# Two-layer streaming encoder on 8 cores: weight layouts, the start of GpSimd's queue, the residual's loads and layer two's first steps

## Chip, cores, metric

The kernel runs on all 8 cores of one Trainium2 chip. Each core works on one of the eight streams alone, with no exchange between cores. The time is the device time of the slowest core in microseconds (us), the median of several runs. Below, PE is TensorE, DVE is VectorE, ACT is ScalarE, POOL is GpSimd, and SP is SyncE, which here only issues DMAs.

## What is computed

One inference step of an encoder with two layers, for 4096 prompt tokens of one stream per core and 32 decode tokens, of width 1024. Each layer adds to x the normed output of its branch:

```python
for layer in range(DEPTH):
    if layer % 2 == 0:
        yp, pp, kp, vp = even_mixer(rmsnorm(xp, norm_pre[layer]), *wts)
    else:
        yp, cp, np_, mp = odd_mixer(rmsnorm(xp, norm_pre[layer]), *wts, ...)
    xp = xp + rmsnorm(yp, norm_post[layer])
...
def even_mixer(h, w_in, w_mix, scale, table, w_out, ...):
    proj = h @ w_in
    u, q, k, v, g_pool, g_att = jnp.split(proj, ...)
    pool_out = multi_scale_pool(u, ...)          # trailing means of 2, 4, 8, 16 tokens, minus the token, w_mix
    att = band_attention_prompt(q, k, v, table)  # own chunk of 64 and the 8 before it, bias by distance
    mixed = jnp.concatenate([pool_out * jax.nn.silu(g_pool), att * jax.nn.silu(g_att)], axis=-1)
    return mixed @ w_out, ...
```

Layer two is an mLSTM mixer (4 heads, matrix memory, chunkwise), with projections q, k, v, o, z and eight gate columns. Weights come in f32 and are used as bf16.

## The kernel before

Everything is written by hand. `plan` makes one global list of steps (layer, step); for each engine a function per layer (`pool0`, `sp0`, `pool1`, ...) turns every step into that engine's instructions. So each engine has one queue, worked off strictly in order, with semaphores between the engines. Where a step stands in the list decides what stands behind what on each engine.

Layer one works on 8 blocks of 512 tokens. A round r (−1 to 7) holds the attention of block r as 20 groups (`qk` on PE, `ex` as exp on ACT at L934, times E on DVE at L1160, `pv` on PE at L783, `norm` with att at L1046), and between them the dense items of `round_items(r)`: the gate ga of block r, the output projection of block r−1, the projections V, k, u, q, gp of block r+1 (PE, L706 and L714), the pool mixer `mix`, and the preparation of block r+2: `ld` (load of x, a tile of 128 tokens, into xr), `sq` (sum of squares on ACT, L885, 1/rms on POOL), `h` (scale on ACT, L890), `hT` (transpose by DMA, issued by SP, L1337).

The output projection of a tile g of 128 tokens is `outs_of`: the load `xq` of the same tile of x (SP, L1384), two halves `out` (PE, L721), the squares on ACT and `post` on POOL; then DVE forms ysb (L1071) and adds x in place, xq <- ysb, prs, xq (L1079), and SP stores xq to x1d (L1388), which layer two reads. xq has two buffers, so the load of tile g waits until tile g−2 is stored. Tiles j = 0 to 3 of a block are called the first to the fourth here. The attention's att and the gated mixer's mixedT (L1144) stand in DVE's queue behind these adds; SP transposes att into mixedT (L1348).

At the start POOL issues the loads of all six groups of columns of layer one's input weights (tile W, L1253: from f32 in DRAM to bf16), of wmix, of the output weights w0out (L1258, one load), and two loads into Wg, the gate columns of layer two (L1262, L1263). DVE then scales the weights by the norm's gain (L1104) before PE uses them. In rounds 0 to 5 POOL also issues 8 `wc` pieces each, which convert layer two's weights from f32 to bf16 in DRAM (w1b, L1281).

In the last round the decode tokens go through layer one as well (steps `s_...`; gate ga with tanh at L967 and gaS at L1183), and two steps `("second",)` call the generator `l1_order`, which puts layer two's preparation into the list: the first call `ld` 0 and 1 (x1d into xr, SP, L1997) and `prepare` 0 and 1 (`sq` on ACT L1649, `h` on ACT L1656, the next `ld`), the second `prepare` 2. Then `wl` loads layer two's weights k and q (POOL, L1306). Layer two runs over 32 chunks of 128 tokens and the decode tokens.

Of the kernel before, what the change touches and what calls it, by code (L numbers as in the profile page):

```python
# [136 lines left out]
W0_COL = {"u": 0, "q": 512, "k": 1024, "V": 1536, "gp": 2048, "ga": 2560}  # L137
W0_AT = {"V": (0, 0), "k": (0, 512), "u": (1, 0), "q": (1, 512), "gp": (2, 0), "ga": (2, 512)}
# [16 lines left out]
def plan(banks):  # L155
# [117 lines left out]
    first(0)  # L273
    first(1)
    step("wu", "V")
# [3 lines left out]
    first(3)  # L279
    while items:  # L280
        dense(items.pop(0))
# [88 lines left out]
def l1_order(banks, order):  # L370
# [86 lines left out]
    prepare(0)  # L457
    prepare(1)
    yield
    prepare(2)  # L460
# [70 lines left out]
def build_nc(marks):  # L531
# [16 lines left out]
    w0in = din("w0in", [128, 8, 3072])  # L548
# [7 lines left out]
    w1in = din("w1in", [128, 8, 5128])  # L556
    w1out = din("w1out", [128, 8, D])
# [18 lines left out]
    with ExitStack() as st:  # L576
# [54 lines left out]
        def layer0():  # L631
# [54 lines left out]
            def w_of(kind):  # L686
                kind = {"kt": "k", "ut": "u"}.get(kind, kind)
                return S["d_wout"].at(0) if kind == "out" else S["v_w"].at(kind)
# [521 lines left out]
            def pool0(e, q):  # L1210
# [38 lines left out]

                e.memset(nhalf[:], -0.5).then_inc(*S["g_set"].tick("nhalf"))  # L1250
                for kind in ("V", "k", "u", "q", "gp", "ga"):
                    co = W0_COL[kind]
                    e.dma_start(out=w0(kind), in_=w0in[:, :, co:co + 512]).then_inc(*S["d_w" + kind].tick(0))  # L1253
                    if kind == "V":
                        e.memset(uT[:, :, 0:16], 0.0).then_inc(*S["g_set"].tick("uT"))
                        e.memset(Vr[:, :, :, 64:65], 2.0).then_inc(*S["g_set"].tick("twos"))
                e.dma_start(out=wmixb[:], in_=wmix).then_inc(*S["d_wmix"].tick(0))
                e.dma_start(out=W[:, 3], in_=w0out).then_inc(*S["d_wout"].tick(0))  # L1258
                e.memset(Wg[:], 0.0).then_inc(*S["g_set"].tick("Wg0"))
                e.memset(ones4[:], 1.0).then_inc(*S["g_set"].tick("ones4"))  # L1260
                q.wait_ge(*S["g_set"].now())
                e.dma_start(out=Wg[:, :, 0:4], in_=w1in[:, :, 5124:5128]).then_inc(*S["d_w1g"].tick(0))  # L1262
                e.dma_start(out=Wg[:, :, 32:36], in_=w1in[:, :, 5120:5124]).then_inc(*S["d_w1g"].tick(1))  # L1263
                def step(s):
# [13 lines left out]
                    elif kind == "wc":  # L1278
                        what, kc = s[1:]
                        src = w1out[:, kc, :] if what == "out" else w1in[:, kc, W1_COL[what]:W1_COL[what] + 1024]  # L1280
                        e.dma_start(out=w1b[:, W1_KINDS.index(what), kc, :], in_=src).then_inc(*S["d_w1c"].tick(what, kc))  # L1281
# [169 lines left out]
        def layer1(S0, S):  # L1451
# [295 lines left out]
            def dve1(e, q):  # L1747

                def step(s):
# [9 lines left out]
                    elif kind == "init":  # L1759
# [3 lines left out]
                        q.wait_ge(*S0["d_w1g"].at(1))  # L1763
# [433 lines left out]
```

## Time and profile before

| what | us |
|---|---|
| median of 3 runs | 1679.14 |
| lowest and highest | 1678.98, 1787.43 |
| the profiled execution's own time | 1685.96 |
| its span on core 4, the slowest | 1684.4 |
| spans of the eight cores | 1668.2 to 1684.4 |
| PE busy in the span | 1460.5 (87%) |
| DVE, ACT, POOL busy | 939.7, 829.7, 291.3 |

The profile is one execution, shown on its slowest core. Busy time is the sum of an engine's instructions; a row of the timeline has its start, its length, the engine and line, what it writes and reads, and in brackets how long the engine had stood idle and whose end released it. In the windows "(x37)" is the number of instructions; the granted clock is a share of 2.4 GHz, DMA share the mean busy share of the 16 DMA engines.

### The profile page before, as it was taken

How to read it: one execution, taken by the hardware profiler on the slowest of the kernel's cores; microseconds unless marked ns; L12 is line 12 of the kernel's file. 1: busy time of each engine (PE TensorE's matmuls, PEld its weight loads, DVE VectorE, ACT ScalarE, POOL GpSimd, SP SyncE). 2: the span in 40 equal slices, each digit the busy share in tenths (PEclk: the TensorE clock that was granted, in tenths of full speed). 3: DMA queues.
4: the chain of work that ended last, by engine and by line, in shares of the span. 5: the costliest groups of instructions: out<-in, count | busy, mean ns of one | idle time of the engine just before them, and what ended most of it. 6: DMA issues, size and time to landing. Idle time of an engine off the chain costs nothing.

```text
span 1684.4 us, 32136 instructions; the slowest of 8 cores (1668.2 to 1684.4 us)
## 1 busy us (share of the span) xinstructions
PE 1460.5 (87%) x10021; PEld 778.6 (46%) x10167; DVE 939.7 (56%) x2165; ACT 829.7 (49%) x1403; POOL 291.3 (17%) x546
## 2 busy tenths in 40 slices
PE   4668888888888899565989999999999999999983
PEld 2223434444444444242545555556555565555541
DVE  2445545455555546355566666756667666666652
ACT  2245454655565655433545455545555455454432
POOL 2203131313131303121011111111111111100100
PEclk9889999999999999778999999999999999999996
DMA  9946547364646446567333343343353443332232
GB/s 185 161 74 98 151 71 168 76 163 81 161 85 157 79 157 88 163 223 237 80 78 88 102 95 97 87 101 90 81 113 76 95 113 75 74 77 57 57 90 71
DMA packets 207735, 184.37 MB, mean 109 GB/s; under 512 B 162829, under 2 KB 174245, under 8 KB 206674
## 3 DMA queue, kind: packets, MB, share of 16 engines
q1 hardware_dynamic: 186498, 147.55, 34.0%
q0 software_dynamic: 21072, 34.75, 12.4%
q8 instruction: 86, 1.41, 0.4%
q14 instruction: 79, 0.65, 0.2%
HBM read 128.71 MB, written 50.79 MB: 107 GB/s over the span
## 4 chain that ended last, share of the span: by engine, by line
PE 62%; DMA 13%; DVE 10%; issue 7%; ACT 5%; SPq 1%; POOL 1%; another core or an unknown queue 1%; DVEq 0%; ACTq 0%; POOLq 0%
PE pD L1539 25%; PE pD L706 9%; PE pD L1518 6%; DMA xq<-xp 6%; PE pD L1549 6%; PE pD L714 3%; PE pD L721 3%; DMA W<-w0in 2%; PE pN L1594 2%; DVE tA L1025 2%; PE pS L1581 2%; DMA mixedT<-att 2%; PE pS L769 2%; PE pN L783 1%; ACT ex L934 1%
## 5 line engine op out<-in xcount | busy, mean ns | idle before, releaser
L1539 PE MATMUL pD<-W,hTa 128*128 128x512 bf16 (+1 forms) x1113 | 266.0, 386 | 2.4 <-issue 0.5
L706 PE MATMUL pD<-W 128*128 128x512 bf16 x1000 | 246.7, 397 | 15.0 <-DVE W L1104 11.2
L1539 PE MATMUL pD<-W,hTb 128*128 128x512 bf16 x927 | 226.2, 391 | 1.7
L934 ACT ACTIVATE ex<-pS 128x1024 bf16<-128x1024 f32 (+3 forms) x156 | 154.1, 988 | 75.5 <-PE pS L769 72.9
L1160 DVE TENSOR_TENSOR ex<-ex,E 128x512 bf16<-128x512 bf16 (+2 forms) x156 | 74.8, 480 | 206.3 <-ACT ex L934 205.8
L1539 PEld LDWEIGHTS pD<-W,hTa 128*128 128x128 bf16 (+1 forms) x1152 | 112.4, 99 | 126.6 <-issue 11.6
L706 PEld LDWEIGHTS pD<-W 128*128 128x128 bf16 x1024 | 99.1, 101 | 139.5 <-issue 41.4
L1539 PEld LDWEIGHTS pD<-W,hTb 128*128 128x128 bf16 x960 | 94.6, 100 | 104.9 <-issue 10.1
L714 PE MATMUL pD<-W 128*128 128x512 bf16 x522 | 131.0, 395 | 10.7 <-DMA W<-h 5.7
L1549 PE MATMUL pD<-W,outT 128*128 128x512 bf16 (+1 forms) x526 | 130.3, 393 | 10.6 <-DMA outT<-outm 6.2
L1911 DVE SCALAR_TENSOR_TENSOR Cf<-Cf,gsb,pN 128x257 f32<-128x257 f32 x256 | 111.9, 479 | 42.5 <-PE pN L1594 41.6
L721 PE MATMUL pD<-W,mixedT 128*128 128x512 bf16 x493 | 120.6, 391 | 14.4 <-DMA mixedT<-att 8.4
L1968 POOL TENSOR_TENSOR ln<-ln,nhalf 128x2 f32<-128x2 f32 (+1 forms) x66 | 46.0, 697 | 488.2 <-DVE ln L1889 488.2
L783 PE MATMUL pN<-Vr,ex 128*128 128x65 bf16 x1200 | 66.1, 200 | 55.2 <-DVE att L1046 49.5
L1728 ACT ACTIVATE junk<-pD 128x512 bf16<-128x512 f32 (+1 forms) x66 | 39.2, 593 | 151.1 <-PE pD L1549 150.4
L783 PEld LDWEIGHTS pN<-Vr,ex 128*128 128x128 bf16 x1200 | 59.4, 102 | 98.3 <-issue 69.2
L714 PEld LDWEIGHTS pD<-W 128*128 128x128 bf16 x544 | 50.7, 101 | 74.9 <-issue 26.1
L1549 PEld LDWEIGHTS pD<-W,outT 128*128 128x128 bf16 (+1 forms) x528 | 52.7, 100 | 70.2 <-issue 18.4
L1707 ACT ACTIVATE Cb<-Cf,gsb 128x514 bf16<-128x514 f32 x128 | 85.0, 717 | 0.0
L1718 ACT ACTIVATE hc<-pS,ln 128x256 f32<-128x256 f32 (+1 forms) x132 | 67.1, 560 | 34.9 <-DVE ln L1895 34.9
L721 PEld LDWEIGHTS pD<-W,mixedT 128*128 128x128 bf16 x512 | 48.1, 100 | 75.7 <-issue 26.8
L1838 DVE TENSOR_TENSOR wv<-pD,gsb 128x512 bf16<-128x512 f32 (+1 forms) x66 | 45.7, 692 | 64.3 <-PE pD L1539 64.3
(203 smaller groups left out, 2238.2 us busy)
## 6 DMA issues: line engine op xcount, KB each, us to landing
xr<-xp SPq DMA_DIRECT2D x32, 512.0 KB, 5.8
xq<-xp SPq DMA_DIRECT2D x32, 512.0 KB, 5.8
x1d<-xq SPq DMA_DIRECT2D x32, 512.0 KB, 3.4
xr<-x1d SPq DMA_DIRECT2D x32, 512.0 KB, 4.5
xq<-x1d SPq DMA_DIRECT2D x32, 512.0 KB, 4.9
yp<-xq SPq DMA_DIRECT2D x32, 512.0 KB, 2.6
W<-w1b POOLq DMA_DIRECT2D x6, 2048.0 KB, 14.7
w1b<-w1in POOLq DMA_DIRECT2D x40, 256.0 KB, 5.3
```

What stands on the lines that cost most here:

```text
L706: i = e.matmul(out=out, lhsT=w[:, kc, c * 128:(c + 1) * 128], rhs=rhs[:, kc, :], start=kc == 0, stop=kc == 7)
L714: i = e.matmul(out=bank(key)[0:nt, :], lhsT=lhs[:, kc, :], rhs=w[:, kc, :], start=kc == 0, stop=kc == 7)
L721: i = e.matmul(out=bank(key)[0:nt, :], lhsT=chunk(kc), rhs=W[:, 3, kc, hf * 512:(hf + 1) * 512], start=kc == 0, stop=kc == 7)
L783: t = e.matmul(out=pN[:, hh, i * 65:(i + 1) * 65], lhsT=ex[:, b, hh, i * 128:(i + 1) * 128], rhs=Vr[:, blk, 2 * hp + hh, :], start=j == 0 ...
L934: e.activation(out=ex[:, b, :, c0:512], in_=pS[:, :, c0:512], func=AF.Exp, scale=0.125).then_inc(*S["a_exp"].tick(s[1:]))
L1160: e.tensor_tensor(out=x, in0=x, in1=t, op=ALU.mult).then_inc(*S["v_PT"].tick(s[1:]))
L1518: i = e.matmul(out=ring(s)[:, f4 * 128:f4 * 128 + nt], lhsT=w1("q")[:, kc, fc * 128:(fc + 1) * 128], rhs=hT1(c)[:, kc, 0:nt], start=kc == ...
L1539: i = e.matmul(out=ring(s)[0:nt, :], lhsT=hT1(c)[:, kc, 0:nt], rhs=w[:, kc, :], start=kc == 0, stop=kc == 7)
L1549: i = e.matmul(out=ring(s)[0:nt, :], lhsT=outT[:, kc, 0:nt], rhs=w[:, kc, :], start=kc == 0, stop=kc == 7)
L1707: e.activation(out=Cb[:, sl2(c), hh, :, :], in_=CF(c)[:, hh, :, :], func=AF.Copy, scale=gsb[:, par(tile_of(c)), k:k + 1]).then_inc(*S["a_C ...
L1718: i = e.activation(out=hc[0:nt, hh * 256:(hh + 1) * 256], in_=pS[0:nt, b, 0:256], func=AF.Identity, scale=ln[0:nt, 3, hh:hh + 1], bias=ln[ ...
L1911: e.scalar_tensor_tensor(out=CF(c)[:, hh, cc, :], in0=CF(c)[:, hh, cc, :], scalar=gsb[:, par(tile_of(c)), k:k + 1], in1=pN[:, cc, 0:257], ...
```

## The change

1. **Layouts in DRAM.** `w0in` was [128, 8, 3072], with a group of columns as a slice; now it is [6, 128, 8, 512], a group contiguous per partition. `w1in` [128, 8, 5128] and `w1out` become one [6, 128, 8, 1024]; layer two's gate columns come padded with zeros as `w1g` [128, 8, 36], loaded into Wg by one load in place of a memset and two loads. The tiles in SBUF are the same.
2. **GpSimd's start.** Only V and k are issued at once. u and q follow after the first tile's 1/rms, gp and ga after the second's, wmix and Wg after the fourth's. w0out is loaded in eight pieces (`wo`) in round 0, and the pieces of w1b move from rounds 0 to 5 to rounds 1 to 6. The output projection waits for the eighth piece.
3. **The residual's x.** `xq` of the first two tiles of a block is requested at the end of the round before its output projection, ahead of that round's last attention transpose in SP's queue; for the last block all four stay where they were in the list.
4. **Layer two's preparation.** What two calls of the generator put into the list is now seven: the loads 0 and 1; sq 0; h 0 and load 2; sq 1; h 1 and load 3; sq 2; h 2 and load 4. They stand between the decode tokens' steps and the output projection.

```diff
 def plan(banks):
-    pieces = [("call", ("wc", kind, kc)) for kind in W1_KINDS for kc in range(8)]
+    pieces = [("call", ("wo", kc)) for kc in range(8)] + [("call", ("wc", kind, kc)) for kind in W1_KINDS for kc in range(8)]
     def outs_of(m, j):
-        return [("call", ("xq", 4 * m + j)), ("out", 4 * m + j, 0), ("out", 4 * m + j, 1)] if m >= 0 else []
+        first = [("call", ("xq", 4 * m + j))] if j >= 2 or m == NMT - 1 else []
+        return first + [("out", 4 * m + j, 0), ("out", 4 * m + j, 1)] if m >= 0 else []
...
         if r == NMT - 1:
-            items += [("s_cpool",), ("s_feat", "u"), ("call", ("s_pool",))] + outs_of(r - 1, 0) + outs_of(r - 1, 1)
-            items += [("s_feat", "q"), ("s_feat", "k")] + outs_of(r - 1, 2) + outs_of(r - 1, 3) + [("s_feat", "gp"), ("second",), ("second",)]
-            items += [("s_tok", kind) for kind in ("ga", "ut", "kt", "V")]
+            go = [("second",)]
+            items += [("s_cpool",), ("s_feat", "u"), ("call", ("s_pool",))] + go + outs_of(r - 1, 0) + [("s_feat", "q")] + go + outs_of(r - 1, 1)
+            items += [("s_feat", "k")] + outs_of(r - 1, 2) + [("s_feat", "gp")] + outs_of(r - 1, 3) + go
+            items += [("s_tok", "ga")] + go + [("s_tok", "ut")] + go + [("s_tok", "kt")] + go + [("s_tok", "V")] + go
...
-        if 0 <= r < 6:
+        items.append(("call", ("xq", 4 * r), ("xq", 4 * r + 1)) if r >= 0 else ("call",))
+        if 0 <= r < 7:
             n = len(items)
             for i in range(8):
                 items.insert(n - (n * i) // 8, pieces[8 * r + 7 - i])
...
     first(0)
+    step("w0", "u")
+    step("w0", "q")
     first(1)
+    step("w0", "gp")
+    step("w0", "ga")
     step("wu", "V")
...
     first(3)
+    step("w0r")
...
 def pool0(...):
-                e.dma_start(out=W[:, 3], in_=w0out).then_inc(*S["d_wout"].tick(0))
-                e.dma_start(out=Wg[:, :, 0:4], in_=w1in[:, :, 5124:5128]).then_inc(*S["d_w1g"].tick(0))
-                e.dma_start(out=Wg[:, :, 32:36], in_=w1in[:, :, 5120:5124]).then_inc(*S["d_w1g"].tick(1))
+                    elif kind == "wo":
+                        kc = s[1]
+                        e.dma_start(out=W[:, 3, kc], in_=w0out[:, kc]).then_inc(*S["d_wout"].tick(kc))
```

How this moves the queues is seen in three places. A name before "<-" is the tile written, W5 is the name that the tiles hT and uT go by; "x2" means two in a row.

POOL at the start, before: all loads stand ahead of the first tile's 1/rms (ms, rs).

```order
L1250 MEMSET nhalf 128x1
L1253 DMA W<-w0in 128x8x512
L1255 MEMSET W5 128x4x16
L1256 MEMSET Vr 128x96
L1253 DMA W<-w0in 128x8x512 x5
L1257 DMA wmixb<-wmix 128x512
L1258 DMA W<-w0out 128x8192
L1259 MEMSET Wg 128x288
L1260 MEMSET ones4 4x128
L1262 DMA Wg<-w1in 128x8x4
L1263 DMA Wg<-w1in 128x8x4
L1235 TENSOR_SCALAR ms<-ms 128x1
```

And now:

```order
L1273 MEMSET nhalf 128x1
L1271 DMA W<-w0in 128x8x512 x2
L1276 MEMSET W5 128x4x16
L1277 MEMSET Vr 128x96
L1255 TENSOR_SCALAR ms<-ms 128x1
L1257 TENSOR_TENSOR rs<-ms,nhalf 128x1
L1271 DMA W<-w0in 128x8x512 x2
L1255 TENSOR_SCALAR ms<-ms 128x1
L1257 TENSOR_TENSOR rs<-ms,nhalf 128x1
L1271 DMA W<-w0in 128x8x512 x2
```

Behind these rows stand the next tiles' ms and rs, then wmix and the one load of Wg; the load of w0out is gone from here.

SP at the end of a round of layer one and the start of the next, before: two loads of x, the last att transpose, two hT, and the loads of xq between the loads of x.

```order
L1319 DMA xr<-xp 128x1024 x2
L1348 DMA_TRANSPOSE mixedT<-att 128x4x128
L1337 DMA_TRANSPOSE W5<-h 128x8x128 x2
L1384 DMA xq<-xp 128x1024
L1319 DMA xr<-xp 128x1024
L1337 DMA_TRANSPOSE W5<-h 128x8x128
L1384 DMA xq<-xp 128x1024
L1388 DMA x1d<-xq 128x1024
```

And now:

```order
L1343 DMA xr<-xp 128x1024 x2
L1408 DMA xq<-xp 128x1024 x2
L1372 DMA_TRANSPOSE mixedT<-att 128x4x128
L1361 DMA_TRANSPOSE W5<-h 128x8x128 x2
L1343 DMA xr<-xp 128x1024
L1361 DMA_TRANSPOSE W5<-h 128x8x128
L1412 DMA x1d<-xq 128x1024
L1343 DMA xr<-xp 128x1024
```

The two loads of xq stand ahead of the round's last att transpose (mixedT <- att); the third and fourth tile's loads come later, as before.

ACT in the last round, around the tanh of the decode tokens' gate (L967 before, L987 now, tA <- pD 32x512), before:

```order
L934 ACTIVATE ex<-pS 128x1024
L962 ACTIVATE tg<-pD 128x128
L1649 ACTIVATE junk,ms<-xr 128x1024
L1656 ACTIVATE h<-xr,rs 128x1024
L1649 ACTIVATE junk,ms<-xr 128x1024
L1656 ACTIVATE h<-xr,rs 128x1024
L1649 ACTIVATE junk,ms<-xr 128x1024
L1656 ACTIVATE h<-xr,rs 128x1024
L967 ACTIVATE tA<-pD 32x512
L934 ACTIVATE ex<-pS 128x1024
```

And now:

```order
L954 ACTIVATE ex<-pS 128x1024
L1680 ACTIVATE h<-xr,rs 128x1024
L987 ACTIVATE tA<-pD 32x512
L954 ACTIVATE ex<-pS 128x1024
L1673 ACTIVATE junk,ms<-xr 128x1024
L875 COPY tA<-pD 32x512
L1003 ACTIVATE tB<-pS 128x2x2x128
L1004 ACTIVATE tB<-pS 32x2x2x32
L954 ACTIVATE ex<-pS 128x1024
L1680 ACTIVATE h<-xr,rs 128x1024
L875 COPY tA<-pD 32x512
```

The three pairs of squares (junk) and scaling (h) for layer two's first tiles no longer stand together ahead of the tanh: the first square stands earlier, among the output projection's squares; the others stand behind it, between the decode tokens' steps.

## Rows read from the trace of the kernel before

**Rows 1.** Windows: stretch, length, busy PE PEld DVE ACT POOL, clock, DMA share, GB/s

```profile
80.00:100.00 20.00, 8.25 (x37) 3.29 (x35) 7.46 (x13) 10.23 (x21) 4.02 (x8) 0.74 0.46 50
660.00:700.00 40.00, 27.99 (x313) 15.42 (x315) 17.18 (x33) 20.67 (x39) 6.54 (x20) 0.93 0.80 166
700.00:740.00 40.00, 20.79 (x203) 11.07 (x204) 17.68 (x40) 14.86 (x20) 3.97 (x9) 0.59 0.73 231
1000.00:1400.00 400.00, 388.09 (x2801) 226.57 (x2834) 258.07 (x701) 213.50 (x383) 49.82 (x110) 0.98 0.39 94
```

**Rows 2.** DMA, 0 to 45 us: queue, packets, MB, share; one issue

```profile
q0 software_dynamic: 3664, 3.70, 64.3%
...
W<-w0out POOLq DMA_DIRECT2D x1, 2048.0 KB, 79.0
```

**Rows 3.** Chain of waits: start, length (us), what

```profile
69.49 16.08 DMA xr<-xp
...
656.61 6.34 DMA mixedT<-att
```

**Rows 4.** DMA issues (section 6): count, KB each, median us to landing

```profile
xr<-xp SPq DMA_DIRECT2D x32, 512.0 KB, 5.8
...
w1b<-w1in POOLq DMA_DIRECT2D x40, 256.0 KB, 5.3
```

**Rows 5.** Timeline, 44 to 96 us, all engines: start, length, instruction, idle before

```profile
61.69 16.37 PE L706 MATMUL pD<-W 128*128 128x512 bf16 x63 [6.49 <-DVE W L1104]
...
85.71 1.06 ACT L885 ACTIVATE junk<-xr 128x1024 bf16<-128x1024 f32 x1 [10.41 <-DMA xr<-xp]
...
93.14 0.29 PE L769 MATMUL pS<-qT,kR 64*128 64x128 bf16 x2 [11.21 <-ACT ex L934]
```

**Rows 6.** Waits of DVE, 120 to 600 us: total, times, longest

```profile
DVE xq L1079 <- DMA xq<-xp: 46.0, 17, 4.8
```

**Rows 7.** Timeline, 345 to 370 and 394 to 414 us, all engines

```profile
349.78 1.29 DVE L1079 SCALAR_TENSOR_TENSOR xq<-ysb,prs,xq 128x1024 f32<-128x1024 f32 x1 [2.20 <-DMA xq<-xp]
...
352.20 0.40 PE L783 MATMUL pN<-Vr,ex 128*128 128x65 bf16 x8 [1.29 <-DVE att L1046]
...
354.01 1.27 SPq L1384 DMA_DIRECT2D xq<-xp  x1
...
367.08 1.28 DVE L1079 SCALAR_TENSOR_TENSOR xq<-ysb,prs,xq 128x1024 f32<-128x1024 f32 x1 [3.88 <-DMA xq<-xp]
...
369.17 0.38 PE L753 MATMUL pD<-pooledT,wmixb 128*128 128x512 bf16 x1 [2.77 <-DVE mixedT L1144]
...
396.93 3.63 SPq L1319 DMA_DIRECT2D xr<-xp  x2
...
412.17 1.20 SPq L1348 DMA_TRANSPOSE mixedT<-att  x1
```

**Rows 8.** Waits of PE, 120 to 600 us

```profile
PE pD L753 <- DVE mixedT L1144: 12.9, 5, 3.4
```

**Rows 9.** Timeline of the passage, 684 to 722 us, all engines

```profile
687.20 1.25 SPq L1997 DMA_DIRECT2D xr<-x1d  x2
...
692.26 1.06 ACT L1649 ACTIVATE junk<-xr 128x1024 bf16<-128x1024 f32 x1 [5.62 <-DMA xr<-x1d]
...
704.40 0.57 ACT L967 ACTIVATE tA<-pD 32x512 f32<-32x512 f32 x1
...
705.08 0.68 DVE L1183 SCALAR_TENSOR_TENSOR gaS<-tA,pD 32x512 bf16<-32x512 f32 x1 [16.40 <-ACT tA L967]
...
708.08 0.60 PE L783 MATMUL pN<-Vr,ex 128*128 128x65 bf16 x8 [17.55 <-DVE att L1046]
...
717.21 2.23 POOL L1306 DMA_DIRECT2D W<-w1b  x4 [12.76 <-PE pD L714]
```

**Rows 10.** Timeline of round 0, 150 to 166 us, all engines

```profile
154.79 1.16 POOL L1281 DMA_DIRECT2D w1b<-w1in  x2
...
163.67 2.72 PE L721 MATMUL pD<-W,mixedT 128*128 128x512 bf16 x6 [3.97 <-DMA mixedT<-att]
```

More of the change, by code:

```diff
@@ L456, in l1_order @@
     put(("ld", 1))
-    prepare(0)
-    prepare(1)
     yield
-    prepare(2)
+    put(("sq", 0))
+    yield
+    put(("h", 0))
+    put(("ld", 2))
+    yield
+    put(("sq", 1))
+    yield
+    put(("h", 1))
+    put(("ld", 3))
+    yield
+    put(("sq", 2))
+    yield
+    put(("h", 2))
+    put(("ld", 4))
     yield
@@ L555, in build_nc @@
     c1 = din("c1", [128, 137])
-    w1in = din("w1in", [128, 8, 5128])
-    w1out = din("w1out", [128, 8, D])
+    w1in = din("w1in", [6, 128, 8, 1024])
+    w1g = din("w1g", [128, 8, 36])
     yp = dout("yp", [T, D])
@@ L687, in w_of @@
                 kind = {"kt": "k", "ut": "u"}.get(kind, kind)
-                return S["d_wout"].at(0) if kind == "out" else S["v_w"].at(kind)
+                return S["d_wout"].at(7) if kind == "out" else S["v_w"].at(kind)
             def ring3(key, n):
@@ L1279, in step @@
                         what, kc = s[1:]
-                        src = w1out[:, kc, :] if what == "out" else w1in[:, kc, W1_COL[what]:W1_COL[what] + 1024]
-                        e.dma_start(out=w1b[:, W1_KINDS.index(what), kc, :], in_=src).then_inc(*S["d_w1c"].tick(what, kc))
+                        n = W1_KINDS.index(what)
+                        e.dma_start(out=w1b[:, n, kc, :], in_=w1in[n, :, kc, :]).then_inc(*S["d_w1c"].tick(what, kc))
+                    elif kind == "w0":
+                        load0(s[1])
+                    elif kind == "w0r":
+                        e.dma_start(out=wmixb[:], in_=wmix).then_inc(*S["d_wmix"].tick(0))
+                        e.dma_start(out=Wg[:], in_=w1g).then_inc(*S["d_w1g"].tick(0))
+                        e.memset(ones4[:], 1.0).then_inc(*S["g_set"].tick("ones4"))
+                    elif kind == "wo":
+                        kc = s[1]
+                        e.dma_start(out=W[:, 3, kc], in_=w0out[:, kc]).then_inc(*S["d_wout"].tick(kc))
                     elif kind == "s_x":
@@ L2161 @@
     c1[:, 128:136] = f(mlstm_norm)[0].reshape(8, 128).T
+    w1g = np.zeros((128, 8, 36), np.float32)
+    w1g[:, :, 0:4] = _relayout_w(np.ascontiguousarray(f(w_in_odd)[0][:, 5124:5128]))
+    w1g[:, :, 32:36] = _relayout_w(np.ascontiguousarray(f(w_in_odd)[0][:, 5120:5124]))
     c1[0:4, 136] = f(b_gate_odd)[0][4:8]
@@ L2165 @@
         "gpost": np.ascontiguousarray(np.broadcast_to(f(norm_post)[None], (128, 2, D))),
-        "w0in": _relayout_w(f(w_in_even)[0]), "w0out": _relayout_w(f(w_out_even)[0]),
+        "w0in": np.ascontiguousarray(np.stack([_relayout_w(np.ascontiguousarray(f(w_in_even)[0][:, W0_COL[k]:W0_COL[k] + 512])) for k in W0_KINDS])),
+        "w0out": _relayout_w(f(w_out_even)[0]),
         "wmix": np.ascontiguousarray(f(w_pool_mix)[0].transpose(1, 0, 2)),
@@ L2172 @@
         "c1": c1,
-        "w1in": _relayout_w(f(w_in_odd)[0]), "w1out": _relayout_w(f(w_out_odd)[0]),
+        "w1in": np.ascontiguousarray(np.stack([_relayout_w(np.ascontiguousarray(x)) for x in [
+            f(w_in_odd)[0][:, W1_COL[k]:W1_COL[k] + 1024] for k in W1_KINDS[:5]] + [f(w_out_odd)[0]]])),
+        "w1g": w1g,
     }
```

21 lines of the change are left out of this document (9 added, 12 removed).

## The prediction

> **What bounds the kernel now.** First the busy time of each engine by stage [rows 1]. In layer two's steady stretch (1000 to 1400 us) PE is busy 388.09 of 400 us at a granted clock of 0.98: there is little to win, and the change doesn't touch its order. Where the change works PE is not the limit all the time: 8.25 of 20 us at 80 to 100, 27.99 of 40 at 660 to 700, 20.79 of 40 at 700 to 740, the last at a clock of 0.59. So I read three places for what PE waits for: the start, the repeating round of layer one, and the passage between the layers.
>
> At the start the DMA engines are the limit: q0, the queue of the weights, holds 64.3% of 16 engines' first 45 us with 3664 packets, and the load of w0out, issued in the first 10 us, lands 79.0 us after its issue [rows 2]. Behind this stands a load of x: issued at 69.49, it takes 16.08 us [rows 3], where the median of such a load is 5.8 us [rows 4]. ACT stands still 10.41 us for it, and as ACT's queue is in order, the exponentials behind it are late too: PE waits 11.21 us for ex and goes on at 93.14 [rows 5].
>
> In a round DVE adds x to the normed output (L1079) and waits for the load of x: 46.0 us in 17 waits, up to 4.8 us [rows 6]. In the round at 330 to 412 us the second, third and fourth tile wait in turn; the second's wait, 2.20 us, and the fourth's, 3.88, stand in [rows 7]. Behind these adds in DVE's queue stand the attention's att and the pool mixer's mixedT. PE waits 1.29 us for att and 2.77 us for mixedT [rows 7]; for mixedT it is 12.9 us in 5 waits, one in each of rounds 1 to 5 [rows 8].
>
> At the passage the loads of x1d go out at 687.20 in SP's queue; ACT waits 5.62 us, then squares and scales three tiles in a row, and the tanh of the decode tokens' gate comes at 704.40. DVE has waited 16.40 us for it, PE 17.55 us; only then, at 717.21, are layer two's first weights read [rows 9].
>
> **The change, part by part.** The sum is made against the profiled execution, 1685.96 us, with a span of 1684.4, so 1.56 us lie around it. The median of the runs shown is 1679.14, 6.82 less; I take the same off at the end.
>
> *Start.* The 2 MB load of w0out leaves the start (it becomes eight pieces in round 0), the two loads of Wg (by the code 2 × 128 × 8 runs of four elements) become one, and u, q, gp and ga are issued a few steps later on POOL, still while V and k occupy the engines. The x load at 69.49 waits for its buffer, so its issue stays; with the queue in front of it shorter it should land 5.8 to 8 us after issue instead of 16.08, that is 8 to 10 us earlier. PE's wait of 11.21 falls to about 2: **−9 us**. Bounds: 0, if gp and ga alone keep the engines as full as now until 85 us, and −11.2, the whole wait. The issue of six loads costs POOL as much as before, only later; it lies beside ACT's squares, which POOL waits for anyway.
>
> *w0out in pieces.* The price is that out's first matmul could wait for the last piece. By the order the eighth stands where now the second of the two pieces of w1b at 154.79 stands [rows 10]; such a load takes 5.3 us [rows 4], so it lands near 161. Out's first matmul comes at 163.67, after 3.97 us for att's transpose [rows 10]: **0**, with some 3 us to spare. Without that cover it costs what the piece is late, up to 5.3 us once. The 48 pieces of w1b move one round later and end in round 6, ahead of their first reader at 717.21 by most of a round. On batching there is a rule against this part. The Trainium skill, "DMA: Bandwidth & Descriptors", section "Bandwidth", asks for DMAs of at least 1 MiB for three quarters of the peak rate. By that rule w0out's pieces of 256 KB move more slowly than the one load of 2 MB, and the sum would be a few us worse if all eight were waited for; by the rows they go one by one beside matmuls, and only the last has a reader near.
>
> *Contiguous weights.* Only the source becomes contiguous. The tile W keeps its layout, 512 elements in bf16 per row. The 3.70 MB of q0 in 3664 packets are 1010 B each [rows 2], one such row of the destination: I expect as many packets of the same size, and **0**. Bounds: 0 to −11 (two waits for scaled weights, the larger 6.49 us [rows 5], the earlier smaller).
>
> *x one round earlier.* xq of the first two tiles is requested ahead of the last attention transpose of the round before. For the first tile nothing waits now; the second's 2.20 us goes, and all behind it in DVE comes that much sooner. The third and fourth stay: their loads (the third's goes out at 354.01 [rows 7]) come in turn behind the transpose, the adds and the stores that free their buffers, so that chain only starts earlier, by 2.20 us. The 1.29 us of PE for att goes, and mixedT comes up to 0.9 us sooner to a PE that is 1.29 us ahead; with what is regained of the clock behind such a stop I take the whole shift, 2.2 to 2.7 us a round (2.7 is the mean of the 17 waits [rows 6]): 5 × 2.4 = **−12 us**. Bounds: 0, if the third tile's load takes all back, and −19.4, if PE's waits of this kind all go: 12.9 for mixedT [rows 8] and five like the 1.29 for att, 6.5. New on SP's queue are two loads ahead of the last att transpose. In the round shown the two loads before them in the queue go from 396.93 on, and the last transpose at 412.17 [rows 7], so they can go some 11 us before att is there, and at 5.8 us each they should land first: 0 (bounds 0 to 2 × 5.8 a round, rival C).
>
> *Layer two's preparation in seven steps.* ACT's three pairs of square and scale, 1.06 to 1.2 us each, some 7 us, go between decode steps and lie beside out's matmuls; the loads of x1d go out right behind the last att transpose (656.61 [rows 3]) instead of at 687.20, so nobody waits for them. The gate's tanh then comes when its matmuls are done, which is when DVE began to wait: 705.08 − 16.40 = 688.7. So 16 of PE's 17.55 us go. Behind the stop PE ran at 0.59: of 708.08 to 717.21, 9.1 us, the part 1 − 0.59/0.93 (0.93 is the clock of the stretch before) is 3.3 us: I take 3. Together **−19 us**. What is late next is the decode tokens' own chain of ACT and DVE, some 1.5 us. Bounds: −6, if only ACT's block goes and something else holds tanh; −26, if all of the wait goes and the whole stretch of 700 to 740 runs at 0.93: 17.55 + 20.79 × 0.37 = 25.2.
>
> Sum: −9 − 12 − 19 = −40. 1685.96 − 40 = 1646; less 6.8 it is **1639 us** for the median.
>
> **Rivals.**
> *A. The layout pays too.* If contiguous reads shorten the weight loads, the waits of the start for u and q, 6.49 us and the smaller one before it, go as well: about 10 more, 1629 us. For it: the loads hold the engines at the start. Against it: the packets are as long as the destination's rows, and these stay. By the Trainium skill, "DMA: Bandwidth & Descriptors", section "Why a DMA increments its semaphore by 16 and not by 1", one descriptor moves one contiguous run of the last dimension; the trace's 1010 B agree with that for the destination's rows.
>
> *B. Part of the gain is given back.* The third and fourth tile's loads form a chain of transpose, load, add, store, load; a stop can move from the second tile to them. The x load at the start may stay slow behind gp and ga, and the passage may meet a next wait. With the start at 4, the rounds at 3 and the passage at 10, the gain is 17: 1662 us. For it: the loads of tiles three and four are already what DVE waits longest for. Against it: in the passage the blocked engine is plainly ACT.
>
> *C. The early loads delay the last transpose.* Slower than before. SP's loads of xq stand ahead of the last att transpose, and PE's first out waits for just that transpose (3.97 us [rows 10]). If the transpose waited until both loads are through, it would cost 2 × 5.8 = 11.6 us at the end of each of seven rounds, 81.2, less 40: +41, 1720 us. It decides from 40/7 = 5.7 us a round (from (40 + 33.6)/7 = 10.5 it is slower by over 2%). For it: one queue and the same engines. Against it: those 11 us.
>
> **How the numbers follow.** Forecast (gain 28 to 52) 0.58; A 0.13; B (gain 6 to 28) 0.24; C 0.05. 2% of 1679, 33.6 us, is about what a measurement of this kernel can tell from no change. So faster means below 1645.6: four fifths of the forecast's 0.58 (0.47) and A: 0.60. Within 2% are the rest of the forecast, B and a little of C: 0.36. Slower: 0.04. The range reaches a little into A and through half of B: 1614 to 1663. The likeliest case's own range is 1627 to 1651.
>
> **What would show it.** Right: PE's wait for ex near 93 us falls below 4 us and the x load near 69 takes under 9; DVE's second tile doesn't wait, the third and fourth still do, with rounds 2 to 3 us shorter; W's loads of w1b come near 699 less what was won before them, and PE has no stop over 3 us before them. Wrong: packets of q0 that are fewer or larger and shorter waits for u and q (A); an att transpose that takes over 8 us at the end of a round (C); waits of the third and fourth tile that grow by what the second lost (B); PE waiting for w0out.

## The result, and the profile after

| | before | changed |
|---|---|---|
| time, us | 1679.14 (median of the runs shown ahead) | 1647.07 (4 runs, 1640.61 to 1647.99) |
| ratio, 95% interval | | 0.9835 [0.981, 0.986] |
| the profiled execution's own time | 1685.96 | 1646.97 |
| its span, slowest core | 1684.4 | 1645.4 |

By the ratio the kernel became 1.65% faster, some 28 us (the two medians are 32 us apart). That is within 2%, but no change at all lies outside the interval. The forecast was 1639 us and a gain of 40 us. The time lies in the range; the gain over 2% that was held likeliest did not come. In some executions half of the chip's cores or more ran long at a lower clock; ratios and intervals leave these out, while a time given as measured is the median of all. Between the two profiled executions the difference is 39.0 us, almost the forecast sum, and this agreement misleads: the experiments show why.

What answers to the rows of before, first the windows (same columns), moved to where the same work now stands: the start 13 us earlier, the passage some 40 us.

```profile
67.00:87.00 20.00, 15.07 (x75) 6.38 (x73) 10.84 (x23) 11.59 (x23) 3.72 (x8) 0.97 0.32 52
620.00:660.00 40.00, 34.24 (x343) 17.82 (x340) 20.47 (x40) 20.99 (x38) 9.59 (x22) 0.91 0.87 158
660.00:700.00 40.00, 27.93 (x252) 14.03 (x249) 21.05 (x47) 19.35 (x27) 4.94 (x11) 0.70 0.91 279
1000.00:1400.00 400.00, 389.80 (x2873) 227.48 (x2872) 259.29 (x700) 216.11 (x385) 48.87 (x108) 0.98 0.37 94
```

Against [rows 1] PE is busy 15.07 instead of 8.25 of 20 us at the start, 34.24 instead of 27.99 and 27.93 instead of 20.79 of 40 us at the passage; layer two's steady part is the same.

The start, in the timeline of all engines (start, length, instruction, idle before):

```profile
8.10 0.22 POOL L1255 TENSOR_SCALAR ms<-ms 128x1 f32<-128x1 f32 x1 [3.85 <-ACT junk L905]
...
10.43 1.01 PE L766 MATMUL pD<-identb,h 128*128 128x128 bf16 x8 [10.43 <-ACT h L910]
...
65.37 8.39 PE L726 MATMUL pD<-W 128*128 128x512 bf16 x32 [5.91 <-DVE W L1124]
...
79.79 0.23 PE L789 MATMUL pS<-qT,kR 64*128 64x128 bf16 x2 [2.14 <-ACT ex L954]
```

PE's wait for ex is 2.14 us instead of 11.21 [rows 5], as forecast. The load of x behind it lands 7.2 us after its issue instead of 16.08 [rows 3], as forecast too, though its issue didn't stay at 69.49 but came at 57.81. PE also began sooner, and that I had not seen. In before the first 1/rms stood behind all of POOL's issues and its first matmul came at 13.58:

```profile
10.29 0.88 POOL L1263 DMA_DIRECT2D Wg<-w1in  x1
11.24 0.22 POOL L1235 TENSOR_SCALAR ms<-ms 128x1 f32<-128x1 f32 x1
...
13.58 1.01 PE L746 MATMUL pD<-identb,h 128*128 128x128 bf16 x8 [13.58 <-ACT h L890]
```

The waits from 120 to 600 us (engine, line, what for: total, times, longest), DVE's and PE's, against [rows 6, 8]:

```profile
DVE xq L1099 <- DMA xq<-xp: 12.7, 9, 3.5
```

```profile
PE pN L803 <- DVE att L1066: 20.9, 5, 4.2
PE pD L741 <- DMA mixedT<-att: 8.7, 5, 3.8
PE pD L773 <- DVE mixedT L1164: 3.7, 5, 2.1
```

DVE waits 12.7 instead of 46.0 us for x, PE 3.7 instead of 12.9 us for mixedT; what is left for att is the five pooled sums.

Out's first matmul and the last piece of w0out (the timeline of round 0, against [rows 10]):

```profile
140.11 0.63 POOL L1305 DMA_DIRECT2D W<-w0out  x1
...
148.68 2.31 PE L741 MATMUL pD<-W,mixedT 128*128 128x512 bf16 x8 [3.78 <-DMA mixedT<-att]
```

No wait for w0out: the matmul follows 8.6 us after the issue and still waits for the transpose.

The passage, against [rows 9]:

```profile
625.87 1.13 SPq L2021 DMA_DIRECT2D xr<-x1d  x2
...
634.13 3.04 PE L741 MATMUL pD<-W,mixedT 128*128 128x512 bf16 x8 [3.55 <-DMA mixedT<-att]
...
642.43 1.05 ACT L1673 ACTIVATE junk<-xr 128x1024 bf16<-128x1024 f32 x1
...
662.59 0.57 ACT L987 ACTIVATE tA<-pD 32x512 f32<-32x512 f32 x1
663.27 0.68 DVE L1203 SCALAR_TENSOR_TENSOR gaS<-tA,pD 32x512 bf16<-32x512 f32 x1 [1.08 <-ACT tA L987]
...
673.98 2.23 POOL L1330 DMA_DIRECT2D W<-w1b  x4 [0.20 <-issue]
```

DVE waits 1.08 us for the tanh instead of 16.40, and layer two's first weights are read at 673.98 instead of 717.21. New is the wait at 634.13: round 7's first out waits 3.55 us for att's transpose, where before it was 0.58.

For comparisons of stages a single core of a single execution turned out too little. The next table has, for several kernels that are described below, the median over the eight cores of each stage's length in the trace: until the first matmul of out in round 1; from there to that of round 6; to that of round 7; to layer two's first weight load; to its first state update (L1911, now L1935); the rest.

| execution | start | rounds 1 to 5 | round 6 | passage | first chunk | rest |
|---|---|---|---|---|---|---|
| before | 161.6 | 410.4 | 84.8 | 53.9 | 93.9 | 867.9 |
| before, again | 157.9 | 404.4 | 85.1 | 53.9 | 92.4 | 868.5 |
| changed | 147.6 | 394.3 | 88.2 | 37.4 | 94.2 | 868.5 |
| changed, again | 147.8 | 391.6 | 87.2 | 39.7 | 96.8 | 866.3 |
| changed, third | 148.7 | 392.7 | 87.6 | 37.8 | 96.3 | 868.7 |
| xq alone | 161.2 | 389.2 | 88.3 | 55.7 | 91.9 | 866.1 |
| preparation alone | 160.3 | 404.4 | 85.4 | 37.3 | 97.2 | 867.8 |
| POOL alone | 150.4 | 403.3 | 88.6 | 55.2 | 94.0 | 868.6 |
| layouts alone | 152.1 | 400.7 | 85.5 | 53.9 | 98.2 | 867.0 |
| w0in alone | 154.1 | 409.7 | 84.8 | 54.5 | 91.8 | 867.7 |
| both parts of the start | 149.2 | 404.5 | 88.3 | 54.0 | 93.7 | 869.0 |

Means of the two executions of before and the three of the changed kernel: start −11.7, rounds 1 to 5 −14.5, round 6 +2.7, passage −15.6, first chunk +2.6, rest −0.4: together −37 us.

### The profile page after: what moved, and what is told of

It reads as the page before. It is cut to its first block, busy times and chain, and to the rows that moved or that the text cites. A ratio compares the mean times of both kernels' runs of the same rounds, so it can differ in the third digit from the quotient of the medians.

```text
span 1645.4 us, 32286 instructions; the slowest of 8 cores (1622.8 to 1645.4 us)
## 1 busy us (share of the span) xinstructions
PE 1470.9 (89%) x10167; PEld 778.2 (47%) x10167; DVE 940.2 (57%) x2165; ACT 829.5 (50%) x1403; POOL 292.5 (18%) x551
## 4 chain that ended last, share of the span: by engine, by line
PE 70%; DMA 9%; DVE 9%; issue 5%; ACT 5%; POOL 0%; SPq 0%; DVEq 0%; ACTq 0%; POOLq 0%
PE pD L1563 25%; PE pD L726 11%; PE pD L1542 7%; PE pD L741 6%; PE pD L1573 6%; PE pD L734 4%; DMA mixedT<-att 4%; PE pN L1618 2%; PE pS L789 2%; DVE tA L1045 2%; DMA W<-w0in 2%; PE pS L1605 2%; PE pN L803 2%; DMA x1d<-xq 1%; DMA W<-h 1%
## 5 line engine op out<-in xcount | busy, mean ns | idle before, releaser
L1563 PE MATMUL pD<-W,hTa 128*128 128x512 bf16 (+1 forms) x1152 | 274.1, 389 | 0.5 <-DVE ysb L1091 0.5
L726 PE MATMUL pD<-W 128*128 128x512 bf16 x1024 | 247.1, 394 | 11.6 <-DVE W L1124 11.6
L1563 PE MATMUL pD<-W,hTb 128*128 128x512 bf16 x960 | 230.4, 390 | 0.0
L741 PE MATMUL pD<-W,mixedT 128*128 128x512 bf16 x512 | 127.4, 401 | 21.0 <-DMA mixedT<-att 15.5
L1935 DVE SCALAR_TENSOR_TENSOR Cf<-Cf,gsb,pN 128x257 f32<-128x257 f32 x256 | 111.9, 478 | 42.7 <-PE pN L1618 41.7
L1573 PEld LDWEIGHTS pD<-W,outT 128*128 128x128 bf16 (+1 forms) x528 | 52.7, 100 | 70.5 <-issue 18.9
L1699 ACT ACTIVATE to<-pD 128x512 f32<-128x512 f32 (+1 forms) x66 | 39.4, 597 | 89.7 <-PE pD L1563 85.2
```

The lines of the kernel that those rows point to most:

```text
L726: i = e.matmul(out=out, lhsT=w[:, kc, c * 128:(c + 1) * 128], rhs=rhs[:, kc, :], start=kc == 0, stop=kc == 7)
L741: i = e.matmul(out=bank(key)[0:nt, :], lhsT=chunk(kc), rhs=W[:, 3, kc, hf * 512:(hf + 1) * 512], start=kc == 0, stop=kc == 7)
L1563: i = e.matmul(out=ring(s)[0:nt, :], lhsT=hT1(c)[:, kc, 0:nt], rhs=w[:, kc, :], start=kc == 0, stop=kc == 7)
L1573: i = e.matmul(out=ring(s)[0:nt, :], lhsT=outT[:, kc, 0:nt], rhs=w[:, kc, :], start=kc == 0, stop=kc == 7)
L1935: e.scalar_tensor_tensor(out=CF(c)[:, hh, cc, :], in0=CF(c)[:, hh, cc, :], scalar=gsb[:, par(tile_of(c)), k:k + 1], in1=pN[:, cc, 0:257], ...
```

## The experiments

**One part at a time.** Four kernels, each the kernel before with one part of the change.

*xq alone:*

```diff
-        return [("call", ("xq", 4 * m + j)), ("out", 4 * m + j, 0), ("out", 4 * m + j, 1)] if m >= 0 else []
+        first = [("call", ("xq", 4 * m + j))] if j >= 2 or m == NMT - 1 else []
+        return first + [("out", 4 * m + j, 0), ("out", 4 * m + j, 1)] if m >= 0 else []
...
+        items.append(("call", ("xq", 4 * r), ("xq", 4 * r + 1)) if r >= 0 else ("call",))
```

> The kernel before with the early requests of xq alone. My theory (the rounds' gain is this part's, and part of it is lost at the start of the last round to other parts): 14 to 19 us faster, the first matmul of out in round 7 some 17 us nearer to that of round 1 than before; PE's waits for mixedT fall from 12.9 us in 5 to under 5. Rival B (the stop moves to the third and fourth tile): under 5 us faster, waits for mixedT stay above 10 us. Rival C (the transpose of att is late by the loads): slower, its wait at the start of a round grows by 3 us or more.

Measured 1664.99 us, ratio 0.994 [0.9915, 0.9966], some 10 us: less than expected, more than rival B's 5. Rounds 1 to 5 are 18 us shorter than the mean of before's two executions, 3 us are lost in round 6 and near 2 in the passage. PE's waits for mixedT are below 5 us, so rival B's stop at the third tile didn't come. Round 6 shows rival C in small. Core 4 at the end of that round, in the timeline:

```profile
629.15 1.10 SPq L1386 DMA_DIRECT2D xq<-xp  x2
631.92 1.40 SPq L1350 DMA_TRANSPOSE mixedT<-att  x1
...
642.11 2.80 PE L723 MATMUL pD<-W,mixedT 128*128 128x512 bf16 x7 [3.97 <-DMA mixedT<-att]
```

Here the loads go out only 2.8 us ahead of the transpose (in the changed kernel's trace it is 11.5 to 12.3 us at the end of rounds 0 to 5, and 2.8 at the end of round 6), and the out matmul behind it waits 3.97 us. In before the loads of xq stood behind the transpose and the wait was 0.58:

```profile
656.61 1.21 SPq L1348 DMA_TRANSPOSE mixedT<-att  x1
657.92 0.53 SPq L1384 DMA_DIRECT2D xq<-xp  x1
...
663.41 0.81 PE L721 MATMUL pD<-W,mixedT 128*128 128x512 bf16 x3 [0.58 <-DMA mixedT<-att]
```

*Preparation alone:* the two calls of the generator become seven, as in the diff of the change.

> The kernel before with layer two's preparation in seven steps alone. My theory as forecast: 19 us faster, PE's wait of 17.55 us gone and nothing of it back. Rival (part is given back, as the loads of x1d now meet the loads of the decode tokens' caches and the last att transpose): 10 to 15 us faster, with the wait for mixedT<-att at the start of round 7 grown from 0.58 to about 3 us. No effect on the time up to 630 us by either.

Measured 1661.24 us, ratio 0.9921 [0.9891, 0.9952], some 13 us. The gain in the passage is there, 16.6 us, and DVE no longer waits for the tanh:

```profile
679.92 0.57 ACT L979 ACTIVATE tA<-pD 32x512 f32<-32x512 f32 x1
680.60 0.68 DVE L1195 SCALAR_TENSOR_TENSOR gaS<-tA,pD 32x512 bf16<-32x512 f32 x1 [1.08 <-ACT tA L979]
```

The rival's size is right and its place wrong. The wait at the start of round 7 did not grow (the median over the cores of PE's gap there is 0.4 us, before 0.5 and 0.6). About 4 us come back later, in layer two's first chunk (97.2 against 92.4 and 93.9). There DVE waits for the decode tokens' and the last block's x, and ddg, which layer two's first chunk needs, is late behind it. Of core 4's waits from 690 to 810 us, first DVE's, then PE's:

```profile
DVE xq L1091 <- DMA xq<-xs: 6.2, 1, 6.2
DVE xq L1091 <- DMA xq<-xp: 5.9, 2, 3.5
```

```profile
PE pD L1571 <- DVE ddg L1825: 9.6, 1, 9.6
```

This chain was there before too, and no shorter on core 4 (8.3 and 7.6 us for x, 8.4 for ddg). On some cores of most executions it is short. In the fifteen traces other than those of the last three kernels below, the first chunk takes 95 to 103 us on 68 cores, and there the wait for the decode tokens' x (xs) is 4.9 us or more and that for ddg 6.9 or more; on the other 52 cores it takes 89 to 95 us, with at most 3.4 and 5.2. With the preparation in seven steps 43 of 64 cores are on the long side, with the old preparation 25 of 56. But the layouts alone, with the old preparation, have 7 of 8, so the part is not shown to be the cause, and why a core falls on the long side is not settled.

*POOL alone:* POOL's new start, w0out in pieces, w1b a round later, with the old layouts (so the steps `load0` and `w0r` read the slices of w0in and w1in that before read).

> The kernel before with POOL's new start, w0out in eight pieces and w1b one round later, but the old layouts in DRAM. My theory (the start's gain is from the order alone: 3 us from the first 1/rms, which no longer stands behind all loads on POOL, and 9 to 12 us from the missing load of w0out): 12 to 15 us faster, first matmul of out in round 1 at 148 to 152. Rival (the layout has a share): 5 to 9 us faster, first matmul of out at 155 to 159.

Measured 1674.41 us, ratio 1.0005 [0.9979, 1.003]: no gain. In the trace the start is what the theory said, 150.4, against 161.6 and 157.9; round 6, which now has pieces of w1b, is 3.6 us longer. So some 9 us at the start leave nothing in the time. The two loads of x issued from 59 to 74 us now land after 3 to 7 us on all cores, so it is POOL's new start that frees them: with the layouts alone it is 15 to 20 us. (Which of the loads that POOL no longer issues first does it was not tried apart.) The new start has a price that the prediction put at nothing: PE waits longer for the scaled weights W. Of its waits on core 4 from 0 to 140 us, two lines of before and two of this kernel:

```profile
PE pD L706 <- DVE W L1104: 11.2, 2, 6.5
PE pD L714 <- DVE W L1104: 3.0, 1, 3.0
```

```profile
PE pD L711 <- DVE W L1109: 13.4, 3, 5.9
PE pD L719 <- DVE W L1109: 6.0, 1, 6.0
```

Over the cores the median of these waits together is 19.1 us, in the two traces of before 12.2 and 11.7, and in the three of the changed kernel 14.8 to 15.2.

*Layouts alone:*

```diff
-                    co = W0_COL[kind]
-                    e.dma_start(out=w0(kind), in_=w0in[:, :, co:co + 512])
+                    e.dma_start(out=w0(kind), in_=w0in[W0_KINDS.index(kind)])
...
-                e.dma_start(out=Wg[:, :, 0:4], in_=w1in[:, :, 5124:5128])
-                e.dma_start(out=Wg[:, :, 32:36], in_=w1in[:, :, 5120:5124])
+                e.dma_start(out=Wg[:], in_=w1g)
```

> The kernel before with the contiguous layouts alone (and one load of Wg in place of a memset and two). My theory: within 3 us of before, as the packets of the weight loads stay at some 1010 B each; DMA packets of Wg fall by about 900. Rival A: 6 to 11 us faster, with the waits for u and q at the start (4.74 and 6.49 us) shorter by half or more.

Measured 1674.19 us, ratio 1.0012 [0.9988, 1.0035]. The time says my theory, the trace half of rival A: the start is 152.1, 6 to 9.5 us shorter. But PE's waits for W, which rival A wanted shorter by half, stay: 12.1 us (median of the cores). What falls is the wait for ex, 7.8 instead of 11.5 and 10.6, and the waits for the first tiles' h, 15.7 instead of 18.9 and 18.6.

*w0in alone:* only layer one's input weights contiguous.

> The kernel before with layer one's input weights contiguous per partition, all else as before. Theory 1 (the reads of the weights are faster when contiguous): the loads of W land at a median near 39 us after issue, as with all layouts changed, where before it was 46, and the first out matmul comes near 152. Theory 2 (the one load of Wg in place of 2048 runs of four elements does it): landing at 46 and the first out matmul near 161.

A single execution, 1672.33 us. The loads' rows (section of DMA issues from 0 to 45 us: count, KB each, median us from issue to landing), first of before, then of this kernel with its queue (packets, MB, share):

```profile
W<-w0in POOLq DMA_DIRECT2D x6, 1024.0 KB, 46.1
```

```profile
q0 software_dynamic: 3950, 3.99, 64.4%
...
W<-w0in POOLq DMA_DIRECT2D x6, 1024.0 KB, 39.2
```

Theory 1 holds: the packets are as long as before (3.99 MB in 3950, 1010 B), and yet the loads land sooner. The 7 us between these two rows are those of the slowest core of each execution. Over the cores the median is 38.5 us here and 39.5 with all layouts, and 40.9 to 43.9 in six executions with the old layout and POOL's old order. The last of the six loads has landed at 62 us in the first two and at 70 to 72 in those six. The start is 154.1, so by these single executions most of what the layouts give is w0in's. The Trainium skill, "DMA: Bandwidth & Descriptors", section "Latency and other measured facts", advises to lay tiles out contiguously in DRAM, or to pad their pitch, where partitions lie a large power of two apart. In the old layout they lay 96 KB apart, no power of two, and contiguous tiles landed sooner all the same: the last of them at 62 against 70 to 72 us.

**Is the first trace of before a usual one?**

> The kernel before once more, for a second trace of it. If the first profiled execution was a slow one: the start as in the first (first out matmul at 160 to 162, median of the cores), but the rounds 1 to 7 some 5 to 10 us shorter than 496, and the middle core's span near 1663 instead of 1671.8. If it was a usual one: 496 and 1672 again.

It was a long one. The second trace has 489.2 us from round 1 to round 7 (median of the cores; the first 495.4) and a middle span of 1661.3 us; the start too was shorter than in the first, 157.9. The core that I read, core 4, was the slowest of a long execution.

**The changed kernel again, and the start's parts together.**

> The changed kernel once more, beside the kernel before on one chip. If the profiled execution of before was a typical one, the gain is the 39 us between the two profiled spans. My theory now: that execution was some 9 us slower than the usual one (in 27 runs on another chip the middle core's span of before was 1663, in the profile 1671.8), and the gain is 25 to 30 us.

Measured 1651.11 us beside 1676.53, ratio 0.9831 [0.9781, 0.9881], 28 us: as expected.

> The changed kernel with the requests of xq and layer two's preparation as before: the start's two parts (POOL's order and the layouts) together. By the profile they bring the first out matmul 14 us forward (161.6 to 147.6, median of the cores). Theory 1 (what the start gains stays): 12 to 14 us faster than before. Theory 2 (what the start gains is given back later, as the two parts alone showed 10 us sooner starts and no shorter time): 0 to 6 us faster; then the stage in which it is lost shows in the trace, by my guess the step from round 6 to round 7 (w1b's pieces now in round 6) and the passage.

Measured 1672.96 us, ratio 0.9983 [0.9962, 1.0005], some 3 us: theory 2. Round 6 is 3 us longer, as guessed, the passage is not. And a third thing shows in this trace, which no theory had: cores 0, 1, 6 and 7 ran from 80 to 220 us at a granted clock near 0.81 in steady work. Windows of core 0:

```profile
100.00:150.00 50.00, 49.24 (x249) 21.43 (x255) 26.80 (x52) 25.96 (x42) 15.64 (x22) 0.81 0.37 57
150.00:200.00 50.00, 49.24 (x289) 22.14 (x293) 25.82 (x43) 24.70 (x39) 7.08 (x18) 0.81 0.66 155
200.00:250.00 50.00, 46.40 (x274) 20.84 (x278) 23.70 (x37) 29.14 (x44) 15.66 (x23) 0.85 0.49 86
```

and of core 2:

```profile
100.00:150.00 50.00, 47.20 (x291) 21.98 (x290) 30.04 (x58) 29.28 (x48) 15.64 (x22) 1.00 0.43 85
150.00:200.00 50.00, 46.52 (x312) 22.01 (x311) 26.15 (x41) 27.61 (x44) 12.46 (x24) 0.97 0.53 133
200.00:250.00 50.00, 43.73 (x287) 20.15 (x285) 27.11 (x45) 27.20 (x43) 12.58 (x24) 0.93 0.72 147
```

Core 0 is busier and has done fewer matmuls (249 against 291 in the first window). The mean span of these four cores is 1667.8 us, of the other four 1653.6.

**What is the start worth?** The rounds' and the passage's parts without the start's, beside the changed kernel on one chip.

> The kernel before with the early requests of xq and the seven steps, without the start's two parts. Theory 1 (the start's gain is mostly eaten by pairs of cores at a clock of 0.81 and by the slowest of eight cores): within 4 us of the changed kernel, ratio to before 0.984 to 0.987, and no pair of cores at 0.81 between 100 and 200 us. Theory 2 (the start's gain stays): 8 to 12 us above the changed kernel, ratio 0.988 to 0.991.

Measured 1661.4 us, ratio 0.9884 [0.9843, 0.9925].

> The changed kernel a third time, to stand beside the others on this chip: ratio to before near 0.983. If the clock of 0.81 belongs to the sooner start, runs with a pair of cores some 0.015 below the others in mean clock appear here and not in e12_xq_prep.

Measured 1655.12 us, ratio 0.9871 [0.9846, 0.9897]. The ratios are 0.0013 apart, 2 us, which fits theory 1 (within 4 us) better than theory 2 (8 to 12), though the intervals are too wide to rule theory 2 out, and both ratios lie above what I expected of them. The other point of theory 1, no pair at the low clock without the new start, fell: cores 4 and 5 ran at 0.79 and 0.78 from 100 to 150 us in the trace of the kernel without it. It is only rarer (below).

> As e12_xq_prep, with the last early requests of xq (end of round 6) back in round 7. Theory: 2 to 3 us below e12_xq_prep, and PE's gap before round 7's first out under 1.5 us where with the early requests it is 2.7 to 3.4.

The edit is `m >= NMT - 2` for `m == NMT - 1` and `0 <= r < NMT - 2` for `r >= 0`. Measured 1656.27 us, ratio 0.9864 [0.983, 0.9898], 3 us below the kernel without it by the ratios, inside their scatter. PE's gap before round 7's first out falls from 2.8 to 1.1 us (median of the cores).

**Can what is given back be had?**

> The changed kernel, but the last of the early requests of xq (at the end of round 6, where POOL also loads the decode tokens' caches) back in round 7. Theory (there, and only there, the two loads delay the last att transpose, rival C in small): PE's gap before round 7's first out falls from 2.7 us to under 1, the step from round 6 to round 7 from 88 to 85 or 86 us, the time is 2 to 3 us below the changed kernel's. Rival (w1b's pieces in round 6 make the step long): gap and step stay.

> The changed kernel with the last early requests back in round 7, once more, beside the changed kernel on one chip. Theory: 2 to 3 us below it. Rival: no difference beyond the scatter of the runs, some 2 us.

The edit of the last kernel on the changed one. First 1644.07 us, ratio 0.9801 [0.9761, 0.9841]; then 1653.45 us beside the changed kernel's 1655.12, ratio 0.9874 [0.984, 0.9908]. The gap falls from 2.7 to 1.1 us, as said, and the two loads now stand behind the transpose (core 4):

```profile
625.37 1.22 SPq L1372 DMA_TRANSPOSE mixedT<-att  x1
626.63 1.10 SPq L2021 DMA_DIRECT2D xr<-x1d  x2
627.83 0.42 SPq L1408 DMA_DIRECT2D xq<-xp  x1
...
632.48 1.89 PE L741 MATMUL pD<-W,mixedT 128*128 128x512 bf16 x8 [0.89 <-DMA mixedT<-att]
```

The mechanism is shown; the step from round 6 to 7 stays at 87 us, so the theory's 85 to 86 is missed, and in the time the edit cannot be told from none. Between its two ratios lies the low clock: of the runs behind the first none of 5 has a pair there, of those behind the second 4 of 5.

> The changed kernel, with the last block's first two xq also requested early, ahead of layer two's first weights. Theory (part of what the preparation won is given back in the last block, where DVE waits for xq and with it ddg and layer two's first chunk are late): from the first weights of layer two to its first state update 90 to 93 us instead of 96, time 3 us below the changed kernel's. Rival (the third and fourth tile's and the decode tokens' loads hold it, which stay): no change.

```diff
-            items += [("call", ("wl", "k"), ("wl", "q"))]
+            items += [("call", ("xq", 4 * r), ("xq", 4 * r + 1), ("wl", "k"), ("wl", "q"))]
```

Measured 1664.87 us, ratio 0.9883 [0.9828, 0.9938]: no gain, and by the ratio worse than the changed kernel, though the intervals overlap. The trace is plainer: the first chunk takes 101.9 us instead of 96. The requests hold SP's queue, and the att transpose behind them is late (core 1):

```profile
691.02 12.06 SPq L1408 DMA_DIRECT2D xq<-xp  x2
703.24 9.36 SPq L1372 DMA_TRANSPOSE mixedT<-att  x1
```

Together they hold it 21.6 us, where in the changed kernel's second trace the transpose alone holds it 15.87 (core 1). PE's gap ahead of the last block grew from 2 to 5.6 us (median of the cores). Here an early request was no gain, as something urgent stood behind it.

> The changed kernel, with the eight pieces of w0out and the 48 of w1b in rounds 0 to 5, up to ten in a round, none in round 6. Theory (w1b's pieces in round 6 cost 3 us there, as the kernel with POOL's part alone showed 88 to 89 us for that step where before has 85): the step from round 6 to 7 falls by 1 to 3 us, rounds 1 to 5 unchanged within 2. Rival: no change, as the transfers are beside other work.

This kernel gave no ratio, as too few of its runs can be compared. Its round 6 took 87.7 us, the same as with the pieces, and rounds 1 to 5 took 401.3 instead of 392 to 394: the theory isn't borne out in either point. In this trace several pairs of cores have the low clock, so the longer rounds are not shown to be the pieces'.

> All three edits together: last early requests late, last block's first two early, no pieces of w1b in round 6. If they add up: 6 to 8 us below the changed kernel, ratio to before near 0.979 where the changed kernel has 0.983. If the time is set by the slowest of eight cores and their scatter: under 3 us.

Measured 1658.07 us, ratio 0.9857 [0.9808, 0.9907]: no better than the changed kernel. No version beats it clearly.

## Why the prediction was right or wrong

**The start, −9.** PE's wait for ex fell by 9.1 us to 2.14, as worked out, and the load of x landed after 7.2 us, within the 5.8 to 8 that were forecast. But the whole start became 11.7 us shorter in the traces, by two terms put at nothing that came out otherwise. The waits for h fell from 18.9 and 18.6 to some 14 us, and those for W rose from some 12 to 15. Two sentences failed. "The issue of six loads ... lies beside ACT's squares, which POOL waits for anyway": the first 1/rms waited for the last issue, not for a square, 3 us. And "Contiguous weights ... 0": with packets of the same length the last of the six loads landed 8 to 10 us sooner. I had taken the packet's length for the whole price and left out how its source is read. Rival A was right that contiguous reads shorten the loads; that PE's waits for W would go, and another 10 us with them, was not.

In the time the start is worth 3 us at most in these comparisons: both parts of the start alone 3; the whole change 2 better than without them; and with the last requests back in round 7, the change with them (0.9874) 2 worse than without (0.9864). That step failed most: a gain in the trace's first 160 us was taken over to the end. Two things that eat it are shown. With the start alone round 6 takes 3 us more. And pairs of cores run at the low clock, each some 15 us longer, and the time is the slowest core's. Of the changed kernel's runs that can be compared, those without such a pair have a median of 1647.0 us (5), those with one 1651.3 (7). In the two comparisons on one chip just named, the cores outside such pairs ended 9 and 10 us sooner with the start's parts (means of 1632.7 against 1641.6, and 1629.9 against 1640.1), so there the start's gain did last to the end; but 4 of 4 and 4 of 5 runs had such a pair, without the parts 1 of 4 and 1 of 4. With the start alone, runs without a pair are 5 us faster than those of before on that chip (medians of 1670.3 against 1675.4) and 6 in the mean of the eight cores. For POOL's part and the layouts, each by itself, some us stay unexplained, and why a pair falls to that clock is open.

**The rounds, −12.** Shown by the part alone, 10 us in the time where it should have been 12; rounds 1 to 5 give 14.5 us in the changed kernel's traces and round 6 takes 2.7 back. The term was right, and so was the mechanism: the second tile's wait goes, PE's waits for mixedT go with it.

**The passage, −19.** The mechanism was right and the size 3.4 us too large for the passage itself, 15.6. DVE's wait for the tanh fell from a median of 16.5 us over the cores to 1.1, so the 16 us came; what is missing is about the 3 us that were added for the clock. The part alone is worth 13 us in the time; 3 to 4 us stand in the first chunk instead, where the longer cores wait for the decode tokens' x. "What is late next is the decode tokens' own chain ... some 1.5 us" missed that wait.

**w0out in pieces, 0.** Right: in the three traces of the changed kernel PE waits for them on no core. The rule on batching of the Trainium skill, "DMA: Bandwidth & Descriptors", section "Bandwidth", was not felt, as the rows had it.

**Rival C** was right in kind at one place, round 6, where the loads go 2.8 us ahead of the transpose: it costs some 3 us once, not 11.6 seven times. The 11 us that I read held for rounds 0 to 5.

**The sum.** The terms by the traces' means add up to −37 where I had −40; against the second trace of before alone they are −32. By the time the parts give 10 + 13 + 3 = 26, and the whole 28 (two comparisons), 22 (a third). The waits themselves were read well, and not only core 4 has them. Over the eight cores the medians for ex, mixedT and the tanh are 11.5, 12.9 and 16.5 us in the first trace and 10.6, 10.5 and 16.5 in the second; only DVE's 46.0 us for x were above the rest, 41.9 and 37.2. What failed is the step from a wait to the time: every wait that goes was added at its full length, the start's 9 us above all where the time shows 3, and what grows elsewhere was put at nothing. In the means that is 5 us in round 6 and the first chunk, and in the time the pairs at the low clock. Taking off 6.82 us at the end set the level right for before, but round 1 to round 7 was 6 us longer in that execution than in the second, and the 39 us between the two profiled spans have the same fault.

## What to carry to other kernels

Compare the stages on all cores and in a second trace before a difference of spans is believed: here 39 us between two slowest cores were 28 in the time. A wait that goes is not yet time; look for the wait that takes its place, as that for W did at the start. Before a load is moved forward in a queue, look at each place where the loop does so and at what is urgent right behind it; round 6 was not like the one that was read. A gain at the start of a program on several cores is worth only what the slowest core keeps of it, so test such a part alone before it is counted.

## What was not expected of the hardware

Pairs of neighbouring cores (0 and 1, 2 and 3, ...) ran at a granted clock of 0.81, between the full 2.4 GHz and 1.2 GHz, early in the program. On core 0 of the kernel with both parts of the start it is 0.81 in each of seven windows of 3 us from 120 to 141 us, so it is no mean of the two levels. It lasts there from about 75 to 235 us, with short dips, and from 250 to 300 us the mean is back at 0.93. I count a pair as low where its mean clock over the run is more than 0.011 below that of the two best pairs of the same run. Of the runs that can be compared, 8 of 86 with the start as before have such a pair, and 28 of 64 with a sooner start in any form; in the changed kernel such a pair is on average 14.8 us longer than the others. What sets it off wasn't tried by itself.

Loads with packets of one length, 1010 B, were done sooner when their source in DRAM was contiguous: the last of six loads of 1024 KB had landed at 62 instead of 70 to 72 us (medians of the cores).
